# A fourth slab buffer in front, another order of the last stage, and the halo's low-rank projection in four quarters

## The edit

- The first twelve jobs use buffers 0, 1, 2, 0, 1, 3 twice over. Buffer 3 (`slab3`, 12,288 bytes a partition) lies over `xt2` and `xt3`, so its first load waits for the norm of the eighth x tile, and the load of the core's own x waits for the second landing in `slab3`. `ktm_h` and `sp_h` move elsewhere.
- The halo's low-rank projection is made in four quarters of 4 matmuls a half, one pair in each halo stage, and VectorE sums them in f32 in SBUF (`nearer`).
- The mod slabs 8 to 11 come behind conv slabs 0 to 3, and 14 and 15 behind output projections 0 and 1.
- The last stage has six `etmp` buffers in place of two; the two halves of `finish` of a tile come behind the residual steps 2 and 3 of the next; for the last tile the upper half is multiplied by the gain ahead of the root mean square, and ScalarE makes its last scaling.

```diff
             mod(mods[s])
-    behind = {0: 8, 2: 9, 4: 10, 5: 14, 6: 11}
...
         jobs.append(("conv", ch, t["w_conv"][ch], KC, 384))
-        if ch in behind:
-            mod(behind[ch])
+        if ch < 4:
+            mod(8 + ch)
...
         jobs.append(("outproj", n, t["w_out"][n], KC, 512))
-        if n == 1:
-            mod(15)
+        if n < 2:
+            mod(14 + n)
...
+def buffer_of(i):
+
+    return (0, 1, 2, 0, 1, 3)[i % 6] if i < 12 else i % NSLAB
+
+
...
             steps += [("shift", 0), ("shift", 1)] + groups[:18]
-            steps += [("mod", m), groups[18], ("cols", m)] + groups[19:] + [("mod", m2), ("cols", m2)]
+            steps += [("mod", m), groups[18], ("cols", m)] + groups[19:] + [("low", 0), ("low", 1), ("mod", m2), ("cols", m2)]
...
     slabs = [alloc(f"slab{i}", [128, KC * 512], BF16) for i in range(NSLAB)]
+    place = {}
+    for i in range(len(JOBS)):
+        place[i] = (buffer_of(i), sum(buffer_of(j) == buffer_of(i) for j in range(i + 1)))
+    user = {(b, n): i for i, (b, n) in place.items()}
...
     vtm_h = palloc("vtm_h", [128, NH, 1024], BF16, 65536)
-    ktm_h = palloc("ktm_h", [128, NH, 512], BF16, 98304)
-    sp_h = [palloc(f"sp_h{i}", [128, 512], F32, 106496 + i * 2048) for i in range(2)]
+    slabs.append(palloc("slab3", [128, 4 * COLS], BF16, 98304))
+    ktm_h = alloc("ktm_h", [128, NH, 512], BF16, off=S_off)
+    sp_h = [alloc(f"sp_h{i}", [128, 512], F32, off=bc_off + 4096 + i * 2048) for i in range(2)]
...
     etmp = [palloc(f"etmp{i}", [128, 512], F32, R1 + 8192 + i * 2048) for i in range(2)]
+    etmp += [palloc(f"etmp{2 + i}", [128, 512], F32, R1 + i * 2048) for i in range(4)]
+    scaled = palloc("scaled", [128, D], F32, 32768)
...
         nk, cols = JOBS[i][3:]
-        return slabs[i % NSLAB][:, 0:nk * cols].rearrange("p (k c) -> p k c", c=cols), 16 * (i // NSLAB + 1)
+        b, turn = place[i]
+        return slabs[b][:, 0:nk * cols].rearrange("p (k c) -> p k c", c=cols), (slab_in[b], 16 * turn)
...
         return kdecf[:, t, :] if d == "f" else Sprevb[:, t - 1, 0:512]
+
+    def added_in(i):
+
+        j = i - (160 - 4 * NT)
+        return etmp[j % 6] if j >= 0 else etmp[i % 2]
...
+            def low_part(n, half):
+                ps = bank("l", 1, n, half)
+                for k in range(4):
+                    ins = pe.matmul(ps[0:32, :], lhsT=wl[:, 4 * n + k, :], rhs=hxh[:, 4 * n + k, half * 512:(half + 1) * 512], start=(k == 0), stop=(k == 3))
+                ins.then_inc(P.sem, P.tick("l", 1, n, half))
+
...
                             if at == 0:
-                                pe.wait_ge(slab_in[i % NSLAB], landed)
+                                pe.wait_ge(*landed)
...
                         elif what == "low":
-                            if at == 0:
+                            if n == 0 and at == 0:
...
                                     pe.wait_ge(wga_in[d], 32)
-                            low_rank(1, at)
+                            low_part(n, at)
...
                             A.known[("hs", n)] = A.n
-                        elif what == "low" and at == 0:
-                            copy(("l", 1, 0), laug[0:32, T:T + 512], B.of("l", 1, 0)[0:32, :])
...
                         part_rstd(("fr", t), t, 36)
+                    act.wait_ge(A.sem, A.n)
+                    act.wait_ge(V.sem, V.at("gain", 3))
+                    act.activation(out=xres[NT - 1][:, 1024:D], in_=scaled[:, 1024:D], func=AF.Copy, scale=stat[:, 37 + 2 * (NT - 1):38 + 2 * (NT - 1)]).then_inc(A.sem, A.tick("out", NT - 1, 1))
...
                 B.give(V, "x", x, 1)
+
+            def low_part(n, half):
+                ps, part = B.of("l", 1, n, half)[0:32, :], nearer["fb"[half]][0:32, :]
+                dve.wait_ge(P.sem, P.at("l", 1, n, half))
+                if n == 0:
+                    dve.tensor_copy(out=part, in_=ps).then_inc(V.sem, V.tick("lp", n, half))
+                else:
+                    dve.wait_ge(V.sem, V.at("lp", n - 1, half))
+                    out = laug[0:32, T + half * 512:T + (half + 1) * 512] if n == 3 else part
+                    dve.tensor_tensor(out=out, in0=ps, in1=part, op=ALU.add).then_inc(V.sem, V.tick("lp", n, half))
+                    if n == 3:
+                        V.known[("l", 1, half)] = V.n
+                B.give(V, "l", 1, n, half)
...
-            def finish(t):
+            def finish(t, *halves):
                 dve.wait_ge(A.sem, A.at("fr", t, "rs"))
-                for half in range(2):
+                for half in halves:
...
-            def residual(key, bufs, gate, q):
+            def by_gain(q):
+                dve.wait_ge(G.sem, G.at("last", NT - 1, q))
+                cols = slice(q * 512, (q + 1) * 512)
+                dve.tensor_tensor(out=scaled[:, cols], in0=xres[NT - 1][:, cols], in1=fgb[:, cols], op=ALU.mult).then_inc(V.sem, V.tick("gain", q))
+
+            def residual(key, gate, q):
...
                 dve.wait_ge(V.sem, gate)
+                back = 2 if i < 130 else 6
                 if i >= 2:
-                    dve.wait_ge(G.sem, G.at("res", i - 2))
-                dve.tensor_tensor(out=bufs[i % 2][:], in0=B.of(*key)[:], in1=bc[:, q * 512:(q + 1) * 512], op=ALU.mult).then_inc(V.sem, V.tick("res", i))
+                    dve.wait_ge(G.sem, G.at("res", i - back))
+                dve.tensor_tensor(out=added_in(i)[:], in0=B.of(*key)[:], in1=bc[:, q * 512:(q + 1) * 512], op=ALU.mult).then_inc(V.sem, V.tick("res", i))
...
                             V.known[("hs", n)] = V.n
-                        elif what == "low" and at == 1:
-                            copy(("l", 1, 1), laug[0:32, T + 512:2 * T], B.of("l", 1, 1)[0:32, :])
+                        elif what == "low":
+                            low_part(n, at)
...
                 elif kind == "last" and n == 1:
-                    for t in range(NT + 1):
-                        if t < NT:
-                            for q in range(4):
-                                residual(("last", t, q), etmp, V.at("bc", 20 + q), q)
-                        if t == 1:
-                            dve.wait_ge(fg_in, 16)
-                        if t >= 1:
-                            finish(t - 1)
+                    for t in range(NT):
+                        for q in range(4):
+                            residual(("last", t, q), V.at("bc", 20 + q), q)
+                            if (t, q) == (1, 2):
+                                dve.wait_ge(fg_in, 16)
+                            if t >= 1 and q >= 2:
+                                finish(t - 1, q - 2)
+                    by_gain(2)
+                    by_gain(3)
+                    finish(NT - 1, 0)
...
                     _, _, src, nk, cols = JOBS[i]
-                    if i >= NSLAB:
-                        pool.wait_ge(P.sem, P.at("job", i - NSLAB))
-                    pool.dma_start(out=slabs[i % NSLAB][:, 0:nk * cols].rearrange("p (s x) -> p s x", s=4), in_=src.rearrange("s p x -> p s x")).then_inc(slab_in[i % NSLAB], 16)
+                    b, turn = place[i]
+                    if turn > 1:
+                        pool.wait_ge(P.sem, P.at("job", user[b, turn - 1]))
+                    elif b == NSLAB:
+                        pool.wait_ge(V.sem, V.at("x", NH - 1, "xn"))
+                    pool.dma_start(out=slabs[b][:, 0:nk * cols].rearrange("p (s x) -> p s x", s=4), in_=src.rearrange("s p x -> p s x")).then_inc(slab_in[b], 16)
...
                 if x == NH:
-                    sp.wait_ge(P.sem, P.at("mod", FIRST[7]))
+                    sp.wait_ge(slab_in[NSLAB], 32)
...
                 for half in range(2):
-                    sp.wait_ge(V.sem, V.at("out", t, half))
+                    if (t, half) == (NT - 1, 1):
+                        sp.wait_ge(A.sem, A.at("out", t, half))
+                    else:
+                        sp.wait_ge(V.sem, V.at("out", t, half))
```

More of the change, by code:

```diff
@@ L370, in program @@
         gate_bias_in = stack.enter_context(nc.semaphore("gate_bias_in"))
-        slab_in = [stack.enter_context(nc.semaphore(f"slab_in{i}")) for i in range(NSLAB)]
+        slab_in = [stack.enter_context(nc.semaphore(f"slab_in{i}")) for i in range(NSLAB + 1)]
         wga_in = {d: stack.enter_context(nc.semaphore(f"wga_in_{d}")) for d in "fb"}
@@ L403, in mod @@
                 slab, landed = slab_of(MOD_AT[n])
-                pe.wait_ge(slab_in[MOD_AT[n] % NSLAB], landed)
+                pe.wait_ge(*landed)
                 ps = bank("mod", n)
@@ L453, in halo_state @@
                     ins.then_inc(P.sem, P.tick("hS", d, half))
+            def low_part(n, half):
[3 more added lines that the diff above has]
+                ins.then_inc(P.sem, P.tick("l", 1, n, half))
             def low_rank(side_no, half):
                 ps = bank("l", side_no, half)
-                out = ps[0:32, :] if side_no else wide(ps[0:32, :])
+                out = wide(ps[0:32, :])
                 for k in range(KC):
```

(11 more changed lines are left out.)

## The program it belongs to

```python
mx = silu(c) @ w_mod + b_mod                      # 6 x 2048: sh1, sc1, gt1, sh2, sc2, gt2
hx = modulate(rmsnorm(x, norm1_g), sh1, sc1)      # context tokens likewise
q, k, v, g, lf, lb, cb, cc, cx = split_proj(hx @ w_in)
la_f = log_sigmoid(lf @ w_gf + b_gf) / 16         # lf, lb: the rank-16 projections
o_x = gla_bidir(q, k, v, la_f, la_b, s_f, s_b)    # forward and backward scans
mix = concat(rmsnorm(o_x) * gla_g * silu(g), cb * conv3(cc * cx)) @ w_out
x_next = x + gt1 * mix
h2 = modulate(rmsnorm(x_next, norm2_g), sh2, sc2)
x_next = x_next + gt2 * ((silu(h2 @ w_ffn_gate) * (h2 @ w_ffn_up)) @ w_ffn_down)
return rmsnorm(x_next, final_g)
```

## The kernel as it stood

| | before |
|---|---|
| median of 3 runs | 1765.31 us (1765.28 to 2055.72) |
| the profiled execution | 1768.19 us |
| its span, slowest core (core 6) | 1766.6 us (cores 1744.1 to 1766.6) |
| TensorE matmuls | 1611.7 us busy, 91% of the span |
| VectorE / ScalarE / GpSimd | 546.6 / 351.9 / 277.7 us busy |
| chain that ended last | PE 82%, DMA 8%, DVE 5%, issue 2%, ACT 1%, POOL 1% |
| landing of a 2 MB FFN slab / a 1.5 MB FFN slab | 14 us / 11.0 us after its issue |
| granted TensorE clock, mean by core | 0.961 to 0.974 |

### Its profile

How to read it: one execution, slowest core, us unless ns; L and a number is a source line. 1 busy time by engine, 2 the same in 40 slices (tenths; PEclk the granted TensorE clock), 3 DMA queues, 4 the chain that set the end, 5 groups by cost and what they waited for, 6 DMA issues and landing times.

```text
span 1766.6 us, 21687 instructions; the slowest of 8 cores (1744.1 to 1766.6 us)
## 1 busy us (share of the span) xinstructions
PE 1611.7 (91%) x8110; PEld 753.0 (43%) x8110; DVE 546.6 (31%) x926; ACT 351.9 (20%) x694; POOL 277.7 (16%) x251
## 2 busy tenths in 40 slices
PE   2667599998999987998999999999999999999996
PEld 2333244444444433444444444444444444444442
DVE  2345281396255522225211121100220111220047
ACT  4410273266232300114010000001001000000124
POOL 1000000000000000343000153000351000450036
PEclk9688799999999988999999999999999999999998
DMA  9988962856585499554578445343254442454423
GB/s 227 187 137 143 167 187 44 157 106 120 96 155 91 83 228 178 124 102 104 106 126 148 72 76 103 61 82 71 47 98 84 83 83 37 72 98 93 86 72 153
DMA packets 50534, 198.29 MB, mean 112 GB/s; under 512 B 2656, under 2 KB 2816, under 8 KB 46976
## 3 DMA queue, kind: packets, MB, share of 16 engines
q0 software_dynamic: 43952, 159.56, 51.5%
q1 hardware_dynamic: 6480, 37.35, 6.0%
HBM read 348.06 MB, written 8.39 MB: 202 GB/s over the span
## 4 chain that ended last, share of the span: by engine, by line
PE 82%; DMA 8%; DVE 5%; issue 2%; ACT 1%; POOL 1%; another core or an unknown queue 0%; DVEq 0%; POOLq 0%; SPq 0%; ACTq 0%
PE psf L399 54%; PE psf L663 14%; PE psf L550 5%; DMA xt<-xs 3%; DMA slab<-w_kv 3%; DMA slab<-w_conv 2%; PE psf L653 2%; PE psf L633 2%; PE psf L461 1%; PE psf L393 1%; PE psf L408 1%; PE psf L419 1%; DVE kf L1042 1%; POOL xres L1298 1%; DVE sp_u L1027 0%
## 5 line engine op out<-in xcount | busy, mean ns | idle before, releaser
L399 PE MATMUL psf<-h2T,slab 128*128 128x512 bf16 x2688 | 582.0, 379 | 0.0
L399 PEld LDWEIGHTS psf<-h2T,slab 128*128 128x128 bf16 x2688 | 262.7, 98 | 319.2 <-issue 4.0
L1298 POOL TENSOR_TENSOR xres<-xres,etmp 128x512 f32<-128x512 f32 x160 | 213.1, 1337 | 243.5 <-DVE etmp L1144 239.5
L663 PE MATMUL psf<-slab,hT 128*128 128x512 bf16 x1152 | 249.1, 379 | 0.0
L399 PE MATMUL psf<-hxT,slab 128*128 128x512 bf16 x1024 | 232.1, 386 | 16.4 <-DMA slab<-w_conv 16.4
L1272 DVE TENSOR_TENSOR hT<-psf,sgate 128x512 bf16<-128x512 f32 x88 | 60.9, 692 | 481.2 <-PE psf L399 481.2
L899 ACT ACTIVATE sgate<-psf 128x512 bf16<-128x512 f32 x88 | 52.5, 597 | 779.9 <-PE psf L399 761.2
L1144 DVE TENSOR_TENSOR etmp<-psf,bc 128x512 f32<-128x512 f32 x160 | 110.1, 691 | 278.1 <-PE psf L663 177.8
L663 PEld LDWEIGHTS psf<-slab,hT 128*128 128x128 bf16 x1152 | 112.7, 98 | 135.9
L399 PEld LDWEIGHTS psf<-hxT,slab 128*128 128x128 bf16 x1024 | 100.9, 100 | 141.0 <-issue 30.6
L550 PE MATMUL psf<-slab,hxh 128*128 128x512 bf16 x384 | 93.8, 404 | 28.6 <-DMA slab<-w_kv 24.3
(11 more groups left out here) (188 smaller groups left out, 1057.2 us busy)
## 6 DMA issues: line engine op xcount, KB each, us to landing
slab<-w_mod POOLq DMA_DIRECT2D x24, 2048.0 KB, 18.5
slab<-w_ffn_gate POOLq DMA_DIRECT2D x11, 2048.0 KB, 14.2
slab<-w_ffn_up POOLq DMA_DIRECT2D x11, 2048.0 KB, 13.9
slab<-w_ffn_down POOLq DMA_DIRECT2D x12, 1536.0 KB, 11.0
xt<-xs SPq DMA_DIRECT2D x16, 1024.0 KB, 12.7
slab<-w_in POOLq DMA_DIRECT2D x6, 2048.0 KB, 26.3
slab<-w_conv POOLq DMA_DIRECT2D x8, 1536.0 KB, 17.5
xres<-xs SPq DMA_DIRECT2D x8, 1024.0 KB, 20.3
```

Of the source, the lines that this page charges most:

```text
L399: ins = pe.matmul(ps, lhsT=lhs(k), rhs=rhs(k), start=(k == 0), stop=(k == KC - 1))
L663: ins = pe.matmul(ps[:], lhsT=hT[:, c, t * 128:(t + 1) * 128], rhs=slab[:, c, :], start=(c == 0), stop=(c == nk - 1))
L1298: pool.tensor_tensor(out=x, in0=x, in1=etmp[added[0] % 2][:], op=ALU.add).then_inc(G.sem, G.tick("res", added[0]))
```

## Timing with the edit

The edit saved 2.4% of the run time.

The kernel took 1724.7 us (median of 4 runs, 1724.05 to 1725.54) against 1767.67 us of the kernel before run beside it; the ratio is 0.9762, with a 95% interval of 0.9742 to 0.9781.

A forecast was written before the change was run, and what follows sets the result against it. Until 200 us the weight stream, not TensorE, was taken to bound the kernel. The terms 13 + 6 + 2 + 12 + 6 = 39 us gave 1726 us; 1 us back for new small waits made 1727 us, range 1713 to 1745.

The forecast's parts named there:

- The weight stream, 13 + 6 us: Halo slabs at the front: a fourth buffer saves 13 us over three rounds; keeping x off the last slab saves 6 us.
- the 14.1, 14.0 and 20.4 us: Front: how long TensorE was said to stand still for halo slabs that share one buffer.
- The last halo stage, 2 us net gained: Behind the last halo slab: the 9.9 us low-rank block shrinks to a quarter, but x is waited for; 2 us net.
- the 7 us that were set against x's wait: Last halo stage: the saving from shrinking the 9.9 us low-rank block to a quarter, before x's later start is counted.
- The conv stage, 12 us: Convolutions: TensorE waits 16.4 us for conv slabs loading beside the residual's x; moving the late mods saves 12 us.
- The 4 us that were held back for tight early mods: Conv stage: four mods in a row make the early ones tight, so 12 us were counted of the 16.4 us waits.
- The end, 6 us: From 1752 us on TensorE idles 14.6 us; six buffers, spread finish halves and the gain multiplied ahead save 6 us.
- The way in which the time could have missed 2%: Late x beside the q slab holds the last halo stage 15 us longer, conv 4 us more: about 1746 us; within 2%: 0.41.

## Review

### Why the prediction was right, and where two of its terms were not

The forecast was 1727 us (1713 to 1745); 1724.7 us was measured. That the total came so close is in part luck: two terms were wrong in opposite directions, 9 us too much at the last halo stage and 13 us too little at the conv stage.

The main cause is the order of the late mod slabs. On its own, in the kernel before, it brought 22 of the 43 us (1740.9 against 1763.1 us), and took the way from the own low-rank block to the output projection from 443.0 to 415.3 us. The fourth buffer with the low-rank quarters brought 17 us alone (1745.6 to 1747.4 us in the four undisturbed executions of twelve; the median of all twelve was 1761.9 us), the new last stage 5.3 us alone.

**The weight stream, 13 + 6 us: right in sum, its second part not shown.** The step was that a halo slab queued ahead takes 4 us out of each of three rounds, and that x no longer delays the last one, 6 us. The last halo slab landed at 176.7 and not 199.5 us, 22.8 us earlier; the stream's DMA share went from 0.88 to 1.04. From one halo slab's issue to the next it took 36.6 and 36.7 us instead of 41.0 and 40.9 us, the 4 us a round that were forecast. The estimate was 4 us short in all. For the 6 us x was to be kept off the last halo slab by waiting for its landing. With x let go at its old point in the new kernel that slab landed at 172.7 to 174.0 us, and with x waiting, on the same chip, at 171.5 to 174.0 us: the wait itself gained nothing that can be seen. One reading was off: the 14.1, 14.0 and 20.4 us in which TensorE was said to stand still are the transfers on the chain; it waited 24.3 us for the first two slabs and 18.4 us for the third. The profile of the kernel before had the room in it: a share of 0.88 while TensorE waited 43 us for these slabs is a stream that pauses for want of a free buffer, not one that is full.

**The last halo stage, 2 us net gained: wrong.** The step was "the low-rank block shrinks to a quarter, but x is waited for instead: 2 us net". The stage took 70.8 us instead of 63.4, 7.4 us lost. The prediction followed the buffers of the first twelve slab loads and not what the fourth frees for the later ones: k's slab was issued at 171.9 and not 256.1 us, 2 MB in the same engines as x, 113 us before TensorE used it (285.2 us). With k's load waiting for the use of the last halo slab, as before the change, the stage took 63.2 us and the kernel 1713.9 us, against 69.5 to 70.1 us for the same stage with k early on the same chip. So k accounts for 6 to 7 of the 9 us between 2 gained and 7.4 lost. That x comes from SyncE's queue and k from GpSimd's does not keep them apart: the DMA share is 1.01 to 1.04 up to 228.5 us, and each of three waits for an x tile on the chain lasts 12 us. The Trainium skill says the same in "DMA: Bandwidth & Descriptors", section "Issuing engines are not separate DMA queues": whichever engine starts them, transfers end up on the same 16 DMA engines and interleave; the trace agrees. The low-rank quarters, the 7 us that were set against x's wait, bring next to nothing beside an early k: with the block in one piece the stage took 69.5 us and the kernel 40.3 us less than before, where the whole change would bring 41.9 us.

**The conv stage, 12 us: right in mechanism, too small by more than half.** The step was that conv slabs load beside the residual's x, and that with the late mods moved the last of them is issued ahead of it. It was issued at 597.1 us, 12 us ahead of x, and at 637.8 us before, 12 us behind x's start. The stage brought 27.5 us, and the output projections took back 2.6 us. The two waits of 8.2 us for conv slabs went, 16.4 us, as forecast. The 4 us that were held back for tight early mods did not come: with four mods in a row there is no wait for a slab there at all. And three costs that hang on the waits or on the mods were not counted:
- The granted clock falls in a wait. In the kernel before the 16 matmuls behind the two waits took 5.74 and 6.20 us, against 3.62 us for 16 elsewhere: 4.7 us. The rows, then the windows of these and of the 150 us ahead (us, busy, PEclk, DMA share, GB/s), are

```profile
645.46 5.74 PE L399 MATMUL psf<-hxT,slab 128*128 128x512 bf16 x16 [8.20 <-DMA slab<-w_conv]
678.65 6.20 PE L399 MATMUL psf<-hxT,slab 128*128 128x512 bf16 x16 [8.17 <-DMA slab<-w_conv]
```

```profile
645.40:651.00 5.60, 5.54 (x16) 2.17 (x17) 0.00 (x0) 0.00 (x0) 0.00 (x0) 0.61 0.99 249
678.60:684.70 6.10, 6.04 (x17) 2.35 (x18) 0.00 (x0) 0.00 (x0) 0.00 (x0) 0.56 1.04 169
484.60:636.20 151.60, 146.28 (x804) 72.50 (x803) 78.01 (x150) 43.29 (x116) 5.93 (x8) 0.99 0.67 120
```

  0.61 and 0.56 of full speed are near the lower of its two levels, 1.2 GHz of 2.4; in the 150 us ahead it is 0.99. The Trainium skill, "TensorE: Matmul & The Clock Gate", section "HAM oscillation — how this bites in real kernels", describes this case: a wait for DMA between blocks of matmuls lets the clock drop, and the next block starts slow. The trace agrees.
- Mod 14 left the conv stage, about 2 us of matmuls, which come again in the output projections.
- TensorE's waits for the row of a mod fell from 1.90 + 1.71 + 1.71 to 1.52 + 1.52 us, 2.3 us less, and a slow block behind the first of them (8.70 against 7.07 us) went, 1.6 us.

16.4 + 4.7 + 2 + 2.3 + 1.6 = 27.0 of the 27.5 us.

**The end, 6 us: right, 1 us too much.** The stretch behind TensorE's last matmul fell from 15.9 to 11.3 us, 4.6 us; alone the part brought 5.3 us. GpSimd's four adds of a tile still fit in the 6.90 us that TensorE needs for it, though barely: in each of the last five tiles before TensorE's end GpSimd is busy for 6.84 to 6.87 us. The adds could have eaten the gain, and did not.

The way in which the time could have missed 2%, x late and beside the q slab, did come, with half its price (7.4 us where 15 were feared) and with k as the larger part of it, 6 to 7 us. How much the q slab beside x costs was not run.

### What to carry to other kernels

- A buffer added to a ring changes the load times of all that follows, not only of the slab that it is meant for. List the issue times of the next three loads and ask what each one will share the DMA engines with; a load that comes too early beside one that is waited for costs time as well. Here k's slab came 84 us earlier than before, and one wait more, on that slab, was worth 6 to 7 us.
- A wait of TensorE for a slab costs more than its length: count the slower block of matmuls behind it, here 2.1 and 2.6 us for waits of 8.2 us.
- What is taken off an engine in a stage is worth little while a transfer ends that stage's waits: 9.2 us of matmuls on the chain hid a wait of 11.8 us, and taking three quarters of them away uncovered it.

### What was not expected of the hardware

With the old front the cores drift apart. Before, the own low-rank block started at 250.0, 261.0, 264.7, 257.2, 251.6, 262.6, 262.9 and 254.0 us on cores 0 to 7: one core of each neighbouring pair early, the other 7 to 11 us late. After, it started between 244.7 and 247.5 us on all. The spans went from 1744.1 to 1766.6 us to 1716.1 to 1722.5 us. The mean start fell from 258.0 to 246.3 us, 11.7 us, and the latest from 264.7 to 247.5 us, 17.2 us; as the slowest core sets the time, a third of the front's gain is this levelling. The kernel with the order of the mods alone keeps the spread (249.6 to 260.4 us), the one with the new front alone does not (241.3 to 243.4 us), so it goes with the front. That it is the pauses of the stream that let them drift is argued: no run took the pauses away and left the rest of the old front. The Trainium skill, "HBM Reference", section "Specifications (TRN2)", has the two cores of a domain share its bandwidth, which fits that the early and the late core are always of one pair; no run here varied what a neighbour loads, so that shared bandwidth is the cause is argued and not shown either.
